# Loading X in three parts and moving a silu and a constant load in a kernel's head

## The edit

- X is loaded by three transfers, each with a semaphore: token tile 0, and the two column halves of token tile 1. ScalarE squares each part of layer 0 when that part is there.
- ScalarE no longer waits for the vector ahead of the squares. Its silu comes in layer 0 after the eight pieces of the first operand, ahead of the split of unit 2.
- ScalarE's loop over the two layers is a Python loop, so its program is written out twice.
- GpSimd issues the load of the constants once the small constants and X are there. VectorE waits for the silu and for the constants ahead of its first product with `crow`.
- TensorE waits for the small constants alone.

```diff
@@ semaphores
-        loaded, cond_ready = sem("loaded"), sem("cond_ready")
+        small_ready, cond_ready = sem("small_ready"), sem("cond_ready")
+        x_load = [sem(f"x_load{j}") for j in range(3)]
@@ sync
             sp.dma_start(ring[:, 0, :], stream[0]).then_inc(w_ready[0], 16)
-            sp.dma_start(SM[:, :], small).then_inc(loaded, 16)
-            sp.dma_start(X[:, :, :], x.rearrange("b (t p) d -> p (b t) d", p=P)).then_inc(loaded, 16)
+            sp.dma_start(SM[:, :], small).then_inc(small_ready, 16)
+            sp.dma_start(X[:, 0, :], x[0, 0:P, :]).then_inc(x_load[0], 16)
+            for half in range(2):
+                cols = slice(half * (DM // 2), (half + 1) * (DM // 2))
+                sp.dma_start(X[:, 1, cols], x[0, P:2 * P, cols]).then_inc(x_load[1 + half], 16)
             sp.dma_start(crow, cond.rearrange("p (a b) -> p a b", a=2)).then_inc(cond_ready, 16)
@@ tensor
-            pe.wait_ge(loaded, 32)
+            pe.wait_ge(small_ready, 16)
@@ scalar
             def square_sums(i):
-                act.wait_ge(x_done, T * i + 1)
+                if i == 0:
+                    act.wait_ge(x_load[0], 16)
+                else:
+                    act.wait_ge(x_done, T * i + 1)
                 f(Xn[:, 0, :], X[:, 0, :], ACT.Square, accum_out=ss2[:, 0:1]).then_inc(sq_done, 1)
                 for half in range(2):
-                    act.wait_ge(x_half if half == 0 else x_done, i + 1 if half == 0 else T * i + 2)
+                    if i == 0:
+                        act.wait_ge(x_load[1 + half], 16)
+                    else:
+                        act.wait_ge(x_half if half == 0 else x_done, i + 1 if half == 0 else T * i + 2)
                     cols = slice(half * (DM // 2), (half + 1) * (DM // 2))
                     f(Xn[:, 1, cols], X[:, 1, cols], ACT.Square, accum_out=xs[:, half:half + 1]).then_inc(sq_done, 1)
...
             high(0, 0, True).then_inc(hi_done, 1)
-            act.wait_ge(loaded, 32)
-            act.wait_ge(cond_ready, 16)
-            f(crow, crow, ACT.Silu).then_inc(c_ready, 1)
-            with act.Fori(0, LAYERS) as l:
+            for l in range(LAYERS):
                 square_sums(l)
                 for b in range(8):
...
                     ins.then_inc(nh_done, 1)
 
+                if l == 0:
+                    act.wait_ge(cond_ready, 16)
+                    f(crow, crow, ACT.Silu).then_inc(c_ready, 1)
                 for c in range(1, R):
                     next_high(l * LAYER_G, c)
@@ gpsimd
+            pool.wait_ge(small_ready, 16)
+            for j in range(3):
+                pool.wait_ge(x_load[j], 16)
             pool.dma_start(area(C1, CONST1_W), const1).then_inc(c1_ready, 16)
-            pool.wait_ge(loaded, 32)
             with pool.Fori(0, LAYERS) as l:
@@ vector
             low(0, 0).then_inc(lo_done, 1)
-            dve.wait_ge(loaded, 32)
+            dve.wait_ge(small_ready, 16)
+            for j in range(3):
+                dve.wait_ge(x_load[j], 16)
             dve.sem_inc(tm_free, 2)
...
-            dve.wait_ge(c_ready, 1)
-            dve.wait_ge(c1_ready, 16)
             with dve.Fori(0, LAYERS) as l:
...
                 dve.wait_ge(nl_done, l * 8 + 8)
                 dve.sem_inc(dve_passed, 1)
+                dve.wait_ge(c_ready, 1)
+                dve.wait_ge(c1_ready, 16)
                 l_ada = l * (ADA_LAYER // 2)
```

## The computation

```python
def _rms_norm(x, g):
    xf = x.astype(jnp.float32)
    y = xf * lax.rsqrt(jnp.mean(xf * xf, axis=-1, keepdims=True) + NORM_EPS)
    return (y * g.astype(jnp.float32)).astype(x.dtype)

def _layer(x, g_pre, g_post, w_in, ...):
    h = _rms_norm(x, g_pre)
    proj = jnp.einsum('bsd,de->bse', h, w_in)
    ...
    return x + _rms_norm(y, g_post)

def first_block(x, ...):
    h = x
    for l in range(DEPTH):            # DEPTH = 2
        h = _layer(h, norm_pre[l], ...)
    return h

def second_block(x, c, w_ada, b_ada, ...):
    c_act = jax.nn.silu(c)
    mod = (c_act @ w_ada[l] + b_ada[l]).reshape(B, 6, 1, D)
    ...
    h = rmsnorm(x, g_norm_mix[l]) * (1.0 + scale1) + shift1
    ...
```

## Baseline

| | |
|---|---|
| median of 3 runs | 3090.91 us (3090.89 to 3096.26) |
| the profiled execution | 3089.23 us, span 3087.5 us |
| mean granted TensorE clock | 0.982 |
| busy: TensorE matmul / VectorE / ScalarE / GpSimd | 96% / 69% / 42% / 11% |
| first instruction of TensorE | 27.28 us |
| DMA | 620.59 MB, mean 201 GB/s |

### Profiler output for the unedited kernel

One profiled execution on the slowest core, in us unless ns is written; L12 is line 12 of the kernel. 1 busy time (PEld: TensorE's weight loads), 2 busy tenths in 40 slices (PEclk: granted clock), 3 DMA queues, 4 the chain that ended last, 5 costly groups with the idle time before them and its releaser, 6 DMA issues. The chain is left out here.

```text
span 3087.5 us, 43925 instructions
## 1 busy us (share of the span) xinstructions
PE 2950.7 (96%) x16000; PEld 2500.2 (81%) x16000; DVE 2135.3 (69%) x2787; ACT 1305.5 (42%) x1626; POOL 324.8 (11%) x316
## 2 busy tenths in 40 slices
PE   6999999999999999899999999999999999999996
PEld 5888788888777888788888788888888888887785
DVE  5587766586675766667569688546885478888644
ACT  4343444443443334354445444444444444444343
POOL 0011001011010001010059700000000000000000
PEclk9999999999999999799999999999999999999998
DMA  7858386766476777227444444555445554454453
GB/s 279 280 210 292 120 289 227 265 222 228 188 247 245 255 283 277 103 96 258 165 151 176 163 178 179 187 190 189 175 174 183 191 189 175 166 179 179 173 191 122
DMA packets 99167, 620.59 MB, mean 201 GB/s; under 512 B 10992, under 2 KB 11120, under 8 KB 36208
## 3 DMA queue, kind: packets, MB, share of 16 engines
q1 hardware_dynamic: 70112, 509.88, 46.0%
q0 software_dynamic: 28944, 109.26, 9.7%
HBM read 616.99 MB, written 2.10 MB: 201 GB/s over the span
## 5 line engine op out<-in xcount | busy, mean ns | idle before, releaser
L945 ACT ACTIVATE wh<-ring 128x2048 fp32r<-128x2048 f32 (+1 forms) x499 | 896.4, 1803 | 1382.5 <-PE ps L509 727.9
L1543 DVE TENSOR_TENSOR wl<-ring,wh 128x2048 fp32r<-128x2048 f32 (+1 forms) x434 | 988.4, 2277 | 669.5 <-ACT wh L945 396.3
L507 PE MATMUL ps<-hhl,wh 128*128 128x512 f32 x3712 | 1324.3, 400 | 28.3 <-DVE wl L1543 13.5
L509 PE MATMUL ps<-hhl,wl 128*128 128x256 f32 x3712 | 1043.1, 281 | 0.0
L507 PEld LDWEIGHTS ps<-hhl,wh 128*128 128x128 f32 x3712 | 700.9, 189 | 195.7 <-DVE wl L1543 16.1
L509 PEld LDWEIGHTS ps<-hhl,wl 128*128 128x128 f32 x3712 | 705.7, 190 | 0.1
L486 PE MATMUL ps<-wh,hhl 128*128 128x512 f32 (+1 forms) x864 | 335.0, 388 | 8.5 <-DVE wl L1543 6.7
L487 PE MATMUL ps<-wl,hhl 128*128 128x512 f32 (+1 forms) x864 | 331.7, 384 | 0.0
L488 PE MATMUL ps<-wh,hhl 128*128 128x512 f32 (+1 forms) x864 | 331.6, 384 | 0.0
L1559 DVE SCALAR_TENSOR_TENSOR aring<-aring,BIG 128x1024 f32<-128x1024 f32 x192 | 233.7, 1220 | 26.0 <-DMA aring<-in_ada 24.5
L857 PE MATMUL ps<-wh,stage_h 128*128 128x512 f32 x768 | 205.7, 390 | 4.1 <-issue 1.9
(11 more groups left out here) (253 smaller groups left out, 2593.6 us busy)
## 6 DMA issues: line engine op xcount, KB each, us to landing
ring<-in_stream SPq DMA_DIRECT2D x480, 1024.0 KB, 4.8
aring<-in_ada POOLq DMA_DIRECT2D x192, 512.0 KB, 4.9
X<-in_x SPq DMA_DIRECT2D x1, 2048.0 KB, 11.7
BIG<-in_nbr_bias POOLq DMA_DIRECT2D x2, 1024.0 KB, 5.3
BIG<-in_g_post POOLq DMA_DIRECT2D x2, 1024.0 KB, 5.4
out<-X SPq DMA_DIRECT2D x2, 1024.0 KB, 4.0
BIG<-in_decays POOLq DMA_DIRECT2D x2, 768.0 KB, 5.4
BIG<-in_cond SPq DMA_DIRECT2D x1, 1024.0 KB, 13.7
```

Of the source, the lines that this page charges most:

```text
L507: mm(ps[:, 4 + c, :], wh[:, c % 2, w], hhl[:, k, :, :].rearrange("p a b -> p (a b)"), start=(k == 0), stop=False, skip_group_check=True)
L509: last = mm(ps[:, 4 + c, 0:SEQ], wl[:, c % 2, w], hh[:, k, :], start=False, stop=(k == KD - 1), skip_group_check=True)
L945: return nc.scalar.activation(o, i, func, **kw)
L1543: return tt(blocks(wl[:, c % 2, :], cols), blocks(ring[:, c, :], cols), blocks(wh[:, c % 2, :].bitcast(F32), cols), ALU.subtract)
```

## On the chip

About level: a run takes 0.27% less time than it did.

The kernel after takes 3078.62 us (median of 20 runs, 3068.28 to 3089.55) against 3086.52 us before (20 runs, 3081.32 to 3096.26): the medians lie 7.9 us apart. The ratio of the runs is 0.9973 with a 95% interval of 0.9961 to 0.9985, which is 8.3 us less, with 4.6 to 12.0 us inside the interval. The profiled execution has a span of 3075.8 us at a mean granted clock of 0.981, against 3087.5 us at 0.982 before.

A forecast was written before the change was run, and what follows sets the result against it. TensorE was taken as the bottleneck, idle until 27.28 us behind a serial chain. From 3090.9 us, minus 10 for the earlier start, plus 0.3 for the silu's new place, came 3081 us; range 3076 to 3087 in 8 of 10 cases.

The forecast's parts named there:

- the 9.7 us in the sum: Whole kernel: 10 us off for TensorE's earlier start, 0.3 us back for the silu's new place, from 3090.9 to 3081 us.
- The silu, the wait for the vector and the load behind it leave the chain: Head, before the squares of X: these three leave the serial chain, helping TensorE start 9.5 to 10.7 us earlier.
- The first half of X there near 9.5 us, X whole near 11.7: Head, load of X: without the constants competing, X lands whole near 11.7 us instead of about 13.5, first half near 9.5.
- The constants' term: Head, load of X: 768 KB of constants no longer compete with X, worth 1.8 us at some 420 GB/s.
- Perhaps a table load ahead of the first square: Head, ScalarE: a possible table load of 1.28 us before the squares, which then end at 13.9 to 15.2 us.
- the 9.5 to 10.7 forecast: Head: TensorE starts 9.5 to 10.7 us earlier than 27.28 us, with rstd and the transposes keeping their length.
- The silu's new place costs 0 to 0.5 us: Behind the first operand: silu and load (3.2 us) make ScalarE 1.0 us late for unit 2's split; cost 0 to 0.5 us.
- The shift survives to the end, less what the clock does: Behind 60 us: TensorE is busy 95 to 97% of each stretch, so the earlier start should last to the end.
- the right worry: 850 us stretch at clock 0.96: a dip a third longer loses 11 us, giving 3092 us; chance of slower 0.04.

## Looking back

### Why the prediction was right, and where two of its steps were off

The prediction gave 3081 us, 3076 to 3087, faster by 10 us; measured were 3078.62 us and a gain of 8.3 us (4.6 to 12.0). The main cause is the one that it named: ahead of the first matmul there was a serial chain (X whole, the conditioning vector, its silu, a table load, the squares of X). With the silu off this chain and X squared part by part, TensorE starts at 16.42 us instead of 27.28, and what follows is bound by TensorE for most of the time and keeps the lead but for the clock. That the time itself came out within 2.4 us is in part luck: the forecast started from 3090.9 us, the median of three runs, and 20 runs of the kernel before gave 3086.52, while the gain was smaller than the 9.7 us in the sum. Moving the silu and its wait alone (with ScalarE's loop written out) started TensorE at 20.54 us, and putting only the silu back into the finished kernel started it at 23.28 instead of 16.42, a loss of 6.86 us.

**What each part was worth.** In this order, from the starts of TensorE:

- Loop over the layers written out: 27.28 to 25.84, 1.44 us.
- Silu and its wait behind the first operand: to 20.54, 5.30 us.
- X in three transfers, squared part by part: to 17.70, 2.84 us.
- Constants behind X: to 16.42, 1.28 us.

**The silu, the wait for the vector and the load behind it leave the chain.** The sum was right, one cause was misplaced. The prediction counted the second table load (19.27 to 20.55 us in the trace before) as the silu's. It belonged to the loop: with only the loop written out it vanished, although the silu still ran directly ahead of the squares, and they followed it at 19.14 us: Square runs with the table that silu had loaded. The Trainium skill, "ScalarE activation tables: per-element evaluation and per-set limits", section "Table sets in the compiler and the runtime", says that the back end places table loads per block; this case's traces agree: in the kernel before a load stood ahead of the first square in each pass of the loop, at 19.27 and at 464.73 us, and with the loop written out both were gone. The load itself took 1.28 us in every trace, which is the 1283 ns that the Trainium skill, "ScalarE: Activation LUTs", section "What ACT_TABLE_LOAD costs", gives. The same section adds a drain of some 1380 ns to every switch to a different set of tables; here the measurement decides otherwise: in the kernel after, the load starts at 25.71 directly behind the scalings and the silu at 27.00, so the switch cost 1.29 us in all.

**The first half of X there near 9.5 us, X whole near 11.7.** The first half released ScalarE at 8.97 us, better than forecast. The end was forecast too early: X was whole at about 12.5 us, not 11.7. The two errors all but cancelled: the squares started 0.5 us early and then lost some 0.6 us in waits for the two halves, and they ended at 13.68 us, where the prediction had 13.9 without a table load and 15.2 with one. Two terms make the late end. The constants' term was mis-sized: 1.8 us by bytes over bandwidth, 1.28 us in TensorE's start when the constants were put first again. And the cost of splitting X was put at nothing: with X in three transfers and the constants beside it, the last part was squared from 13.91 us, while X in one transfer was whole at 13.5. The bandwidth dips in all three kernels that load X in three transfers, to 221, 243 and 238 GB/s in one slice of 1.5 us, with the constants beside X or behind it, and in none of the three that load it in one. Why three transfers make a dip stays open.

**Perhaps a table load ahead of the first square.** There was none; the table loaded at 0.86 us served the copy and the square. So TensorE started 10.86 us earlier, just above the 9.5 to 10.7 forecast.

**The silu's new place costs 0 to 0.5 us.** It did: 0.3 us, the only wait of TensorE between 20 and 60 us, for the split of the third unit.

**The shift survives to the end, less what the clock does.** Right in the main, and the clock was the right worry, but not all of the changes on the way are the clock's. The lead (how much earlier the kernel after splits the same unit of weights) was 10.85 us at 63 us and 10.78 at 190, fell to 5.37 at 1059 and was 11.75 at 3001. From 826 to 1059 us the same 1107 matmuls took 2.98 us longer in the kernel after, with 20.5 us at the lower level of the clock against 13.6 before; 6.8 us more at half speed cost 3.4 us. From 2161 to 2373 the same 1306 matmuls took 209.80 us against 212.49, at a clock of 1.00 in both; four kernels that carry only parts of the change had 212.48 to 212.51 there. These 2.69 us are neither the head nor the granted clock, and their cause is open.

The whole time goes by 2.94 us for 0.001 of mean granted clock, over 99 runs of six kernels (before, after and those four), and at equal clock the kernel after is 10.0 us faster, 8.0 to 12.0, which agrees with the 10.86 us of the head; how much of it may come from the open 2.69 us these runs cannot say. The plain gain of 8.3 us, 4.6 to 12.0, holds 10.86 as well. The mean clock was 0.9822 in the 20 runs of the kernel after and 0.9832 in 35 runs of the kernel before at another time; for the 20 runs that the gain of 8.3 us is measured against no clock is on record but one, 0.982. So whether the change costs some of the clock stays open.

### What to carry to other kernels

When one engine is busy to the end, a microsecond by which it starts earlier is about a microsecond of the whole (10.86 us earlier here, 10.0 us less at equal clock): walk back from its first instruction, and move off that chain what is first needed later (here a silu whose result, ready at 19.25 us, nobody used before 39.71, and 768 KB of constants). Look at what a loop's entry adds on the chain too; a table load of 1.28 us stood there only because a loop began, as writing the loop out showed. Splitting a load to start on its first part can make its last part later; count that too. A gain of 10 us in a kernel whose runs spread by 20 us is seen with few runs in the head of the trace, and in the times only when they are compared at equal granted clock.

### What was not expected of the hardware

- The mean granted clock of one core's run varied from 0.979 to 0.987 between executions of these kernels, and the time went with it: 2.94 us for 0.001. In the kernel after, the one run at 0.979 took 3086.05 us and the one at 0.986 took 3068.53 us.
- A silu's table load can run ahead of the wait for its data: with the silu back ahead of the squares and one wait only before it, the load ran at 7.66 us in idle time; in the two kernels with two waits before it (X, then the vector) it ran at 16.03 to 16.05, behind both, and cost 1.28 us on the chain. That the number of waits decides this is a guess from these three traces; no run changed it alone.
- X in three transfers (one token tile, then two halves of its rows) in place of one came with a dip to 221 to 243 GB/s in one slice of 1.5 us, in a phase that moved over 400 with one transfer. The dip was there with the constants' queue beside X (238) and without it (221 and 243).
- The same 1306 matmuls took 212.48 to 212.51 us in five kernels and 209.80 in one, all at a granted clock of 1.00. What makes this difference of 1.3% is open.
